# A two-layer hybrid backbone on eight cores: the convolutions' even inverse two steps behind, modulation slabs spread over the MLP, loads awaited by their readers

**Profile.** One profiled execution on the slowest core, in us unless ns is written; L12 is line 12 of the kernel. 1 busy time (PEld: TensorE's weight loads), 2 busy tenths in 40 slices (PEclk: granted clock), 3 DMA queues, 4 the chain that ended last, 5 costly groups with the idle time before them and its releaser, 6 DMA issues.

```text
span 2755.5 us, 37434 instructions; the slowest of 8 cores (2726.4 to 2755.5 us)
## 1 busy us (share of the span) xinstructions
PE 2117.9 (77%) x12368; PEld 1058.2 (38%) x12368; DVE 966.6 (35%) x1693; ACT 936.4 (34%) x1496; POOL 751.0 (27%) x762
## 2 busy tenths in 40 slices
PE   4677386868356688697979977878456588999999
PEld 1233163534233333343434454544233333444444
DVE  4642434446234343212121434445334334203113
ACT  2231558686001025020202458787101016120120
POOL 0244242410132303242424033320132312251331
PEclk8688789989678799898989988989678789999999
DMA  9687444230632240636271033230532340313213
GB/s 213 109 202 170 98 98 95 65 82 3 164 115 82 88 69 1 81 49 80 43 95 28 1 82 97 64 94 5 151 112 77 111 69 1 46 16 61 34 29 122
DMA packets 204304, 220.91 MB, mean 80 GB/s; under 512 B 11670, under 2 KB 161463, under 8 KB 202679
## 3 DMA queue, kind: packets, MB, share of 16 engines
q0 software_dynamic: 105056, 75.32, 20.1%
q1 hardware_dynamic: 99064, 143.21, 16.2%
HBM read 251.85 MB, written 41.94 MB: 107 GB/s over the span
## 4 chain that ended last, share of the span: by engine, by line
PE 66%; ACT 9%; issue 8%; DVE 7%; DMA 5%; SPq 2%; POOL 1%; ACTq 1%; POOLq 0%; DVEq 0%
PE ps L1496 15%; PE ps L1509 15%; PE ps L1243 4%; PE ps L804 4%; PE ps L1260 4%; PE ps L1127 3%; PE ps L385 3%; PE ps L1483 3%; DMA sl<-w_mod 2%; PE ps L819 2%; PE ps L1274 2%; SPq L211 2%; PE ps L963 2%; ACT PT L1029 2%; ACT hT L660 2%
## 5 line engine op out<-in xcount | busy, mean ns | idle before, releaser
L1496 PE MATMUL ps<-hT,wr 128*128 128x512 bf16 x2048 | 449.2, 382 | 16.8 <-ACT rl L1538 16.8
L1509 PE MATMUL ps<-yT,wr 128*128 128x512 bf16 x2048 | 453.6, 383 | 0.0
L1566 DVE SCALAR_TENSOR_TENSOR xT<-ps,modv,xT 128x512 f32<-128x512 f32 x256 | 192.3, 751 | 732.8 <-PE ps L1509 732.8
L1538 ACT ACTIVATE rl<-ps 128x512 bf16<-128x512 f32 x256 | 152.4, 597 | 677.3 <-PE ps L1496 665.3
L1601 POOL TENSOR_TENSOR yT<-rl 128x512 bf16<-128x512 bf16 x256 | 265.0, 1038 | 338.4 <-ACT rl L1538 338.4
L1496 PEld LDWEIGHTS ps<-hT,wr 128*128 128x128 bf16 x2048 | 201.1, 98 | 262.7 <-issue 25.6
L1509 PEld LDWEIGHTS ps<-yT,wr 128*128 128x128 bf16 x2048 | 200.3, 99 | 241.6 <-issue 8.5
L1260 PE MATMUL ps<-fr,Y 128*128 128x512 bf16 x256 | 114.1, 625 | 181.4 <-DVE Y L1352 177.3
L1029 ACT ACTIVATE PT<-ps 128x576 bf16<-128x576 f32 (+7 forms) x256 | 156.9, 639 | 7.5 <-PE ps L963 5.0
L1048 DVE TENSOR_TENSOR PT<-PT,ebt 128x576 bf16<-128x576 bf16 (+7 forms) x256 | 112.4, 449 | 128.5 <-ACT PT L1029 126.1
L963 PE MATMUL ps<-yT,KTz 128*128 128x512 bf16 (+1 forms) x448 | 118.0, 343 | 46.8 <-ACT PT L1029 45.9
(11 more groups left out here) (167 smaller groups left out, 2969.3 us busy)
## 6 DMA issues: line engine op xcount, KB each, us to landing
fr<-fwdE SPq DMA_DIRECT2D x64, 256.0 KB, 3.2
kb<-khat SPq DMA_DIRECT2D x64, 256.0 KB, 3.0
fr<-invE SPq DMA_DIRECT2D x64, 256.0 KB, 2.8
wr<-w_up POOLq DMA_DIRECT2D x16, 1024.0 KB, 13.8
wr<-w_down POOLq DMA_DIRECT2D x16, 1024.0 KB, 9.5
ebt<-biasbank SPq DMA_DIRECT2D x16, 960.0 KB, 5.2
slab<-w_mod POOLq DMA_DIRECT2D x24, 512.0 KB, 8.7
oddt<-oddt SPq DMA_DIRECT2D x24, 512.0 KB, 8.4
```

Of the source, the lines that this page charges most:

```text
L1496: m = pe.matmul(BANK[n % 4], lhsT=ring[r % 4][:, k, (fc % 4) * 128:(fc % 4 + 1) * 128], rhs=hT[:, k, blk(b)], start=(k == 0), stop=(k == 7))
L1509: m = pe.matmul(BANK[n % 4], lhsT=ring[r % 4][:, fc, (dc % 4) * 128:(dc % 4 + 1) * 128], rhs=actT[:, fc, blk(b)], start=(fc == 0), stop=(f ...
L1538: act.activation(out=rl[n % 2][:, :], in_=BANK[n % 4], func=AF.Relu).then_inc(*sig("rl", l, fg, n))
L1566: dve.scalar_tensor_tensor(out=xT[:, dc, blk(b)], in0=BANK[n % 4], scalar=modv[:, l, 40 + dc:41 + dc], in1=xT[:, dc, blk(b)], op0=ALU.mult ...
```

**Starting point.**

| What | Value |
|---|---|
| median of three runs | 2838.89 us (2747.57 to 2939.98) |
| profiled execution | 2757.19 us, span 2755.5 us on core 3 |
| spans of the eight cores | 2726.4 to 2755.5 us |
| busy, share of the span | PE 77%, VectorE 35%, ScalarE 34%, GpSimd 27% |
| chain that ended last | PE 66%, ACT 9%, issue 8%, DVE 7%, DMA 5% |
| waits for w_mod slabs on that chain, layer 0's MLP | 23.21, 21.83 and 20.39 us |
| MLP of layer 1, from 2324.05 us | eight groups of about 55.25 us, no gap |

**Computes.**

```python
def trunk_layer(x, cond, ...):                     # x (2048 tokens, 1024) per core, two layers
    shift1, scale1, gate1, shift2, scale2, gate2 = split(silu(cond) @ w_mod + b_mod, 6)
    h = rms_norm(x, norm1_g) * (1 + scale1) + shift1
    u_pool, u_hy, u_q, u_k, u_v = split(h @ w_in)
    y_pool = pool_mixer(u_pool)                    # windowed means, per-group linear
    x1, x2, z = split(short_conv(u_hy))            # width 3
    for o, gate in enumerate((x1, x2)):            # two long convolutions by FFT, 256 channels
        z = gate * (irfft(rfft(z, 2 * L) * filter_hat[o])[:L] + hy_bias[o] * z)
    y_na = attend(rms_norm(u_q), rms_norm(u_k), u_v)   # 8 heads of 64
    x = x + gate1 * (concat(y_pool, z, y_na) @ w_out)
    h = rms_norm(x, norm2_g) * (1 + scale2) + shift2
    return x + gate2 * (square(relu(h @ w_up)) @ w_down)    # d_ff 4096
```

**Change tried.** Four things change. In the long convolutions the even inverse of step j - 2 follows the forward transforms of step j, Y0 has three buffers instead of two, and VectorE's `y_real` follows the products of its own step. In the tail, four of a group's eight slabs are used among the up matmuls and four among the down matmuls, and the loads are issued accordingly. `end_stage` waits for stores alone, so that a load is awaited by whatever reads it. The barrier between attention's projections and attention itself is gone; waits of the readers and a new layout of the buffers take its place.

```diff
-    sp_loads = {}
-    def sp_dma(out, in_, name, *key):
+    sp_stores = {}
+    def sp_dma(out, in_, name, *key, store=False):
         sp.dma_start(out=out, in_=in_).then_inc(*dsig(name, *key))
-        sp_loads[name] = (name, *key)
+        if store:
+            sp_stores[name] = (name, *key)
...
-        for name in list(sp_loads):
-            sp.wait_ge(*at(*sp_loads[name]))
+        for name in list(sp_stores):
+            sp.wait_ge(*at(*sp_stores[name]))
...
         pe_proj()
         act_proj()
         dve_proj()
         pool_proj()
         sp_proj()
-        end_stage()
...
+            act.wait_ge(*at("qkn", *K, 15))
+            for i in (14, 15):
+                act.wait_ge(*at("vaug", *K, i))
+                act.wait_ge(*at(f"vout{i % 2}", *K, i))
+            act.wait_ge(*at("kcT", *K))
...
-        Y0 = A.s("Y0", [128, 2, 2, 256], BF16)
+        Y0 = A.s("Y0", [128, 3, 2, 256], BF16)
...
-                for j in range(9):
+                for j in range(10):
                     if j < 8:
                         out += [("f", o, j, 0), ("f", o, j, 1)]
-                    if j >= 1:
-                        out += [("i", o, j - 1, 0), ("i", o, j - 1, 1)]
+                    if j >= 2:
+                        out += [("i", o, j - 2, 0), ("i", o, j - 2, 1)]
...
                     forward(o, j, 0)
                     forward(o, j, 1)
-                    inverse_even(o, j - 1)
+                    if j >= 2:
+                        inverse_even(o, j - 2)
+                inverse_even(o, 6)
                 inverse_even(o, 7)
...
                     products(o, j)
-                    if j >= 1:
-                        y_real(o, j - 1)
-                y_real(o, 7)
+                    y_real(o, j)
...
                     m.then_inc(*sig("up", l, fg, n))
+                    if not last and fg < 3 and n % 8 == 7:
+                        pe_slab(slabs, l + 1, fg * 8 + n // 8)
...
-                    if not last and fg < 3 and n % 4 == 3:
-                        sl = fg * 8 + n // 4
-                        pe_slab(slabs, l + 1, sl)
+                    if not last and fg < 3 and n % 8 == 7:
+                        pe_slab(slabs, l + 1, fg * 8 + 4 + n // 8)
...
                 load(r)
+                if r == 2 and not last:
+                    load_slab(slabs, l + 1, 0)
+                    load_slab(slabs, l + 1, 1)
...
+                    if not last and fg < 3 and n % 8 == 1 and n > 1:
+                        load_slab(slabs, l + 1, fg * 8 + n // 8 + 1)
+                    if n == 17 and 1 <= fg < 3:
+                        load(fg * 4 + 4)
+                if fg == 0:
+                    load(4)
+                    if not last:
+                        prefetch("pool", l + 1)
                 if fg < 3:
-                    r0, s0 = fg * 4 + 4, fg * 8
-                    load(r0)
-                    load(r0 + 1)
-                    for x in range(6 if not last else 0):
-                        load_slab(slabs, l + 1, s0 + x)
-                    load(r0 + 2)
-                    for x in range(6, 8 if not last else 6):
-                        load_slab(slabs, l + 1, s0 + x)
-                    load(r0 + 3)
+                    load(fg * 4 + 5)
+                    for x in range(5, 7 if not last else 5):
+                        load_slab(slabs, l + 1, fg * 8 + x)
+                    load(fg * 4 + 6)
+                    for x in range(7, 10 if not last else 7):
+                        if fg * 8 + x < NSL:
+                            load_slab(slabs, l + 1, fg * 8 + x)
+                    load(fg * 4 + 7)
```

More of the change, by code:

```diff
@@ L217, in end_stage @@
         stage_no[0] += 1
-        for name in list(sp_loads):
-            sp.wait_ge(*at(*sp_loads[name]))
-        sp_loads.clear()
+        for name in list(sp_stores):
+            sp.wait_ge(*at(*sp_stores[name]))
+        sp_stores.clear()
         for e in (pe, act, dve, pool, sp):
@@ L242, in build_nc @@
     sp_dma(onesh[:, :], onesh_d, "const", 5)
+    sp.wait_ge(*at("const", 5))
     end_stage()
@@ L561, in sp_store @@
                     sp_dma(khat[l, o, j, m_, :, ri * 256:(ri + 1) * 256], buf[l][q % 2][:, o * 256:(o + 1) * 256],
-                           f"khst{q % 2}", l, q, m_ * 2 + o)
+                           f"khst{q % 2}", l, q, m_ * 2 + o, store=True)
         def sp_ring(l, q):
@@ L601, in sp_prologue @@
             sp_dma(xT[:, 7, :], x_in[7 * 128:8 * 128, :], "xin1", 7)
+            sp.wait_ge(*at("xin0", 3))
+            sp.wait_ge(*at("xin1", 7))
         pe_prologue()
@@ L781, in attn_phase @@
         markB = A.mark()
+        NP = 8
+        PT = A.s("PT", [128, NP, 13 * 64], BF16)
+        ytok = [A.s(f"ytok{i}", [128, 16, 128], BF16) for i in range(2)]
+        rcp = [A.s(f"rcp{i}", [128, 4], F32) for i in range(2)]
+        A.reset(markB)
         sq = [A.s(f"sq{i}", [128, 512], BF16) for i in range(2)]
         rs = [A.s(f"rs{i}", [128, 512], F32) for i in range(2)]
+        kcf = A.s("kcf", [128, 2, 256], BF16)
+        vf = [A.s(f"vf{i}", [128, 256], F32) for i in range(2)]
+        A.reset(markB + NP * 13 * 128)
         kf = [A.s(f"kf{i}", [128, 512], F32) for i in range(2)]
-        vf = [A.s(f"vf{i}", [128, 256], F32) for i in range(2)]
-        gprod = A.s("gprod", [128, 1], F32)
-        kcf = A.s("kcf", [128, 2, 256], BF16)
         KcTz = A.at("KcTz", [128, 4, 256], BF16, YT_OFF + 2 * 4096)
@@ L859, in dve_proj @@
         def dve_proj():
-            dve.tensor_tensor(out=gprod[:, :], in0=gq, in1=gk, op=ALU.mult)
             dve.memset(Vaug[:, :, :, 64:65], 1.0).then_inc(*sig("vones", *K))
@@ L920, in sp_proj @@
                         sp_dma(k_out[l, hh * 256 + (x - 2) * 128:hh * 256 + (x - 1) * 128, blk(b)], kf[kn % 2][:, :],
-                               f"kout{kn % 2}", *K, kn)
+                               f"kout{kn % 2}", *K, kn, store=True)
                     sp.wait_ge(*at("vf", *K, i))
[L923 to L929, removed]
-        end_stage()
[L932 to L936, removed]
+                    sp_dma(v_out[l, i * 128:(i + 1) * 128, hh * 256:(hh + 1) * 256], vf[i % 2][:, :], f"vout{i % 2}", *K, i,
+                           store=True)
         done_at = [[i for i in range(16) if tiles_of(i)[-1] == j] for j in range(16)]
@@ L951, in ctx @@
                     pe.wait_ge(*at("ctxp", *K, *divmod(hl * 8 + n - 1, 8)))
+                else:
+                    pe.wait_ge(*at("kcT", *K))
+                    pe.wait_ge(*at("kz", *K, 3))
+                    pe.wait_ge(*at("qkn", *K, 15))
+                    pe.wait_ge(*at("qkln", *K, 15))
                 pe.matmul(BANK[4], lhsT=KcTz[:, hl, t * 128:(t + 1) * 128], rhs=yT[:, ysl + hl // 2, blk(b)],
@@ L959, in scores @@
                     pe.wait_ge(*at("prob", *K, s - 2))
+                elif s == 0:
+                    pe.wait_ge(*at("qkn", *K, 15))
+                    pe.wait_ge(*at("ktz", *K, 7, 1))
+                    pe.wait_ge(*at("kz", *K, 3))
                 w = (r1 - r0) * 64
@@ L968, in pv @@
                 g = hl * 4 + i // 4
+                if hl == 0 and i == 0:
+                    pe.wait_ge(*at("Vc", *K))
+                    pe.wait_ge(*at("vaug", *K, 15))
+                    pe.wait_ge(*at("vones", *K))
                 if i % 4 == 0:
@@ L1036, in dve_attn @@
         def dve_attn():
+            for i in (14, 15):
+                dve.wait_ge(*at(f"vout{i % 2}", *K, i))
+            dve.wait_ge(*at("vaug", *K, 15))
+            dve.wait_ge(*at("qkn", *K, 15))
+            dve.wait_ge(*at("kcT", *K))
             dve.memset(PT[:, :, 0:64], 0.0)
@@ L1057, in norm @@
                 dve.wait_ge(*at("rcp", *K, g))
+                if g == 0:
+                    for kn in (6, 7):
+                        dve.wait_ge(*at(f"kout{kn % 2}", *K, kn))
+                        dve.wait_ge(*at("ktz", *K, kn, 1))
                 r_ = rc[:, :]
@@ L1090, in sp_attn @@
                        f"ebt{hl % 2}", *K, hl)
+        pe_proj()
+        act_proj()
+        dve_proj()
+        pool_proj()
+        sp_proj()
+        pool.wait_ge(*at("vmm", *K, 15))
+        pool.wait_ge(*at("qkmm", *K, 15))
         if hh == 0:
@@ L1259, in inverse_even @@
                         for tb in range(2):
-                            m = pe.matmul(INV[0][cc * 2 + tb], lhsT=Y0[:, j % 2, ri, cc * 128:(cc + 1) * 128],
+                            m = pe.matmul(INV[0][cc * 2 + tb], lhsT=Y0[:, j % 3, ri, cc * 128:(cc + 1) * 128],
                                           rhs=ring[t % NF][:, tb * 512:(tb + 1) * 512], start=(j == 0 and ri == 0),
@@ L1346, in y_real @@
                 dve.wait_ge(*at("uv", l, o, j, 2))
-                if j >= 2:
-                    dve.wait_ge(*at("ie", l, o, j - 2, 1))
+                if j >= 3:
+                    dve.wait_ge(*at("ie", l, o, j - 3, 1))
                 elif o == 1:
                     dve.wait_ge(*at("io", l, 0, 3))
```

(27 more changed lines are left out.)

**Forecast.** The prediction took waits to bound two stretches, the convolutions' steps and layer 0's MLP slabs. Savings of 171 + 62 + 8 + 3 = 244 us from 2757 gave 2513, stated as 2510 us, 8 in 10 between 2430 and 2590.

**After the run.** Run time went down by 6.9%.

The kernel takes 2557 us where the one before took 2748 to 2757: the ratio is 0.9308, with a 95% interval of 0.9285 to 0.933. The profiled execution took 2556.59 us against 2757.19, 200.6 us less. Most of these kernels also have executions in which one die runs at a lower clock (2768.57 us once for this one); all times, medians and ratios here leave them out. The experiments ran on two chips, and the kernel before took 2745 to 2766 us beside them, so small differences between two variants are read from the stages of their traces and not from the times alone.

A forecast was written before the change was run, and what follows sets the result against it.

The forecast's parts named there:

- This latency leaves the loop: Long convolutions: with the inverse two steps behind and y_real after its own products, the wait for same-step products leaves the loop.
- Steps of 7.5 us instead of 13.6: Long convolutions: a step falls from 13.6 to 7.5 us, saving 6.1 us in each of 28 steps, 171 us.
- Four resources near 5 us: Convolution step: TensorE about 5.2 us, loads about 5 at share 1, VectorE about 4.7, GpSimd 4.1.
- coupled by a ring of five tiles and three filter buffers: Convolutions: the ring and buffers, not deepened, keep the four resources from all overlapping, so 7.5 us a step.
- Slabs, 62 of 65 us of waits back: Layer 0's MLP: three slab waits, 65 us in all; spread, slabs have over 20 us before use; 62 us saved.
- The fear that the loads among GpSimd's squares would hold TensorE up: Both MLPs: weight loads cost more than slabs gave; with convolution steps starved at 13.6 us, 2765 us; slower: chance 0.01.
- Start of the convolutions, 4 us in each layer: Convolutions' start: no wait for the whole odd table, but first tile still issued behind it; 4 us, twice.
- Attention's missing barrier, 3 us in all: Attention: removing the barrier saves only 3 us in all, because ScalarE's exponential of the bias ends last there.

**Why the direction was right and the size of the convolutions' steps was not.**

The main cause of the outcome is the convolutions' loop. Before, the inverse of step j - 1 waited for VectorE's `y_real`, which stood behind the products of step j, and these waited for the forward transforms of step j: forward, ScalarE, VectorE and inverse added up to 13.6 us a step. With the order put back alone, the kernel took 2698 us instead of 2557, so that this is worth 141 of the 200 us, and the convolutions of both layers took 511 us instead of 372. The rest is the MLP's slabs: with the old tail put back alone, all eight slabs of a group among the down matmuls, the kernel took 2605 and 2619 us, 55 us more, and the chain showed three waits of 17 to 19 us again.

- **"This latency leaves the loop"**, by the later inverse and the earlier `y_real` together, was right, and more than was needed was done. With `y_real` moved alone the kernel took 2572 us, with the distance of two steps alone 2564 us, with both 2557. For the loop to break it is enough that either the inverse's input is finished in its own step or the inverse comes later; the prediction took them as one.
- **Steps of 7.5 us instead of 13.6, so 6.1 us saved in each of 28 steps, 171 us:** this is the term that was mis-sized: the steps gave 124 us, 47 less than forecast. Two things went into it. First, not all 28 steps lasted 13.6 us: the first step of each of the four convolutions took 5.46 us before, since no inverse lies in it, and the average was 12.63. The chain shows the long steps only; counting 28 of them claimed 27 us that were never there. Second, the step after the change is 8.21 us on average and not 7.5, which is 20 us over the 28 steps. The 7.5 was a margin of half on top of resources near 5 us, and no row gave it; that it came so near is in part luck, because what filled it was something else, as the next two points say.
- **"Four resources near 5 us"**, that is TensorE, the loads, VectorE at 4.7 and GpSimd at 4.1 us a step, was wrong for VectorE. Its 4.7 us were read from a stretch in which GpSimd stood still while VectorE worked. There an operation of 256 columns took 0.42 us, and GpSimd started when VectorE had ended (start us, us):

```profile
778.97 0.42 DVE L1338 TENSOR_TENSOR Pt<-Pt,kb 128x256 f32<-128x256 f32 x1
780.32 0.42 DVE L1352 TENSOR_TENSOR Y<-uv,uv 128x256 bf16<-128x256 f32 x1
780.88 0.72 POOL L1392 TENSOR_TENSOR uv<-T 128x256 f32<-128x256 f32 x1 [9.26 <-DVE Y L1352]
```

  Once both overlap, VectorE's step is 6.66 us: four operations of 256 columns go from 0.42 to 0.94 us. One step of VectorE (DVE) and GpSimd (POOL) after the change:

```profile
744.95 0.75 DVE L1359 SCALAR_TENSOR_TENSOR Pt<-ps,small,om 128x512 f32<-128x512 f32 x1 [2.33 <-ACT om L1344]
745.61 0.74 DVE L1361 SCALAR_TENSOR_TENSOR om<-ps,small,om 128x512 f32<-128x512 f32 x1
746.27 0.68 DVE L1365 TENSOR_TENSOR T<-Pt,kb 128x512 f32<-128x512 f32 x1
746.87 0.68 DVE L1368 TENSOR_TENSOR S<-om,kb 128x512 f32<-128x512 f32 x1
747.16 0.98 POOL L1423 TENSOR_TENSOR uv<-T 128x256 f32<-128x256 f32 x1 [3.27 <-DVE T L1365]
747.47 0.95 DVE L1370 TENSOR_TENSOR Pt<-Pt,kb 128x256 f32<-128x256 f32 x1
748.10 0.90 POOL L1423 TENSOR_TENSOR uv<-S 128x256 f32<-128x256 f32 x1
748.34 0.94 DVE L1371 TENSOR_TENSOR Pt<-Pt,kb 128x256 f32<-128x256 f32 x1
749.21 0.41 DVE L1374 TENSOR_TENSOR om<-om,kb 128x256 f32<-128x256 f32 x1
749.49 0.72 POOL L1423 TENSOR_TENSOR uv<-Pt 128x256 f32<-128x256 f32 x1 [0.49 <-DVE Pt L1371]
749.54 0.95 DVE L1375 TENSOR_TENSOR om<-om,kb 128x256 f32<-128x256 f32 x1
750.42 0.41 DVE L1384 TENSOR_TENSOR Y<-uv,uv 128x256 bf16<-128x256 f32 x1
750.64 0.77 POOL L1423 TENSOR_TENSOR uv<-om 128x256 f32<-128x256 f32 x1 [0.43 <-DVE om L1375]
750.75 0.94 DVE L1385 TENSOR_TENSOR Y<-uv,uv 128x256 bf16<-128x256 f32 x1
751.56 0.72 POOL L1430 TENSOR_TENSOR Y<-uv,uv 128x256 bf16<-128x256 f32 x1
751.62 0.74 DVE L1359 SCALAR_TENSOR_TENSOR Pt<-ps,small,om 128x512 f32<-128x512 f32 x1
```

  From 744.95 to 751.62 VectorE never waits. Its four operations of 0.94 or 0.95 us are those that start while a GpSimd operation is running; the two of the same shape that start while GpSimd stands still take 0.41 us. With the spectra on another queue and GpSimd's operations cut to an eighth of their columns, the four took 0.42 to 0.48 us and the kernel 2480 us, against 2529 us with them whole. The Trainium skill, "SBUF — State Buffer", section "Who interferes with whom", says that a VectorE instruction with two inputs in SBUF contends with a GpSimd instruction that reads SBUF. The trace agrees with that rule: the four slow ones have both inputs in SBUF, and the first operation of a step, which reads one input from PSUM, keeps its 0.74 us at 751.62 beside a GpSimd operation that started at 751.56.
- **That the resources, "coupled by a ring of five tiles and three filter buffers", would not all overlap** named the right place and not the mechanism. SyncE's queue issues in order, and its wait for a free spectrum buffer, which VectorE's products release late in a step, stood ahead of the inverse and forward tiles, whose slots were free. The queue spent 113.3 of the 187 us from 718 to 905 us in that wait, 31.4 of them in the turn between the two convolutions. Steps near VectorE's pace (6.67 us) took turns with steps that waited for a tile (8.3 to 11.6 us). With only the spectra's loads moved to ScalarE's queue the steps fell to 6.72 us on average and the kernel to 2529 us.
- **Slabs, 62 of 65 us of waits back by spreading them over the MLP:** right. It was 64.4 us by the two traces and 55 us with the old tail put back alone; the waits that vanished were 57 us in the median of the cores. The fear that the loads among GpSimd's squares would hold TensorE up did not come true: an issue takes 0.94 us, GpSimd waits 0.69 us for ScalarE at nearly every square, and layer 1's MLP keeps its groups of 55.25 us.
- **Start of the convolutions, 4 us in each layer, because the first transform no longer waits for the whole odd table:** too much for layer 0, 1.7 us there; in layer 1 it was 4.2 us (31.8 to 27.6). In layer 0, from the last matmul of the short convolution to the first forward matmul it took 34.4 us before (684.9 to 719.3) and 32.7 us after (685.9 to 718.7). The first tile was issued 4.6 us earlier and landed after 7.55 us instead of 3.58, behind the odd table. These 6 us are part of what the convolutions' stretch gained outside the steps, 137 - 124 = 13 us. The rest is in the turn from the first to the second convolution, 36.8 us instead of 41.7 in layer 0 and 40.7 instead of 41.7 in layer 1, and in the part behind the last step, 24.0 us instead of 26.9 in layer 0; the two short convolutions took 1.7 us longer in all.
- **Attention's missing barrier, 3 us in all:** not borne out. From the last matmul of the projections to the first exponential of attention it took 7.43 us before and 6.48 after, in the first half of layer 0; TensorE started 2 us earlier and waited for ScalarE's exponential of the bias. But this microsecond doesn't reach the end of the stage. On the slowest cores the short convolution behind attention begins at 641.61 us before and at 641.76 after. In layer 1 the time from the last convolution of layer 0 to that point is 854 us in the median of the cores after the change, and also 854 before it once the slab waits are taken off. The barrier was not put back alone.

The sum came out 43 us short by the profiled executions (244 forecast, 200.6 measured), and the steps' 47 us are that gap. The other terms missed by 2 to 3 us each, and the turns and last parts of the convolutions, which no term held, gave some 7 us on top.

**What to carry to other kernels.**

When a loop's latency is taken out, count its steps one by one before multiplying (the first ones often lack the long wait), and expect the next limit from engines that never worked at the same time before: a busy time read while the neighbour stood still is a lower bound. In a queue that issues in order, put a load whose buffer is released late behind those whose slots are free, or on another queue; here that alone was worth 28 us. Try each half of a change of order alone: either of the two here gave 90% or more of it.

**What the runs showed of the hardware that was not expected.**

- A VectorE product of 128x256 f32 with both operands in SBUF takes 0.41 us alone and 0.94 to 0.95 us when it starts beside a running GpSimd operation of the same size; the GpSimd operation suffers too, from 0.72 to 0.98 us for the first combine of a step. VectorE's step was 6.66 us so, and 4.83 us at best with GpSimd's operations cut to 32 columns.
- The convolutions' loads ran at 116 GB/s before, at 181 after the change and at 243 in the fastest variant, on a core with seven others doing the same; a 256 KB tile of the inverse table took 2.8 us to land in the median of the kernel before and 4.2 us after the change.
- The granted clock of TensorE in the middle of the first convolution rose as the steps got shorter and TensorE idled less: 0.74 with steps of 13.6 us, 0.81 with 8.2, 0.91 with 6.7 and 1.00 with 5.8 (averages of the kernels' steps). The 8 inverse matmuls took 3.57 us at the lower level (1.2 GHz) and 1.89 us at the higher (2.4 GHz).
